# A two-layer hybrid decoder trunk on eight cores: every tile of the pre-feed-forward norm turned by DMA transposes

### What does this kernel compute?

```python
for l in range(2):
    hn = rms_norm(h, norm_mix[l])                      # D = 1024
    q, k, v, g_out, g_lr, xp, u, vv, gates = split(hn @ w_in[l])
    o = gla(q, k, v, logsigmoid(g_lr @ w_gk2 + b_gk) / 16)   # 4 heads, state 128 x 256
    A = (rms_norm(o) * silu(g_out)) @ w_br_a
    B = (windowed_mean(xp; 2, 4, 8, 16) - xp) mapped per group, scaled, @ w_br_b
    C = (gelu(u) * (tril(w_s) @ gelu(vv) + b_s)) @ w_br_c
    ga, gb, gc = sigmoid(gates)
    h = h + (ga * A + gb * B + gc * C) @ w_out[l]
    hn = rms_norm(h, norm_ffn[l])
    h = h + (relu(hn @ w_ff1[l]) ** 2) @ w_ff2[l]      # D_FF = 4096
y = rms_norm(h, norm_final)
```

### What does the change do?

The blocks have 3, 4, 4, 3 and 3 tiles instead of 3, 3, 3, 4 and 4. In `out_block` the norm of every tile is turned by a DMA transpose, where before only those of blocks 2 to 4 were (11 of 17 tiles in each layer). Four of the weight loads of the feed-forward (`b01`, `a10`, `a11`, `b10`) are not issued before tile 5 (the first two) or tile 16 (the last two) of `hn` has been turned. Loads of small constants wait for tile 5 of `hn` instead of a weight slot. The fusing of the pooling map into `w_br_b` moves from the head of the first gated block to between its branch A groups. The low-rank weight is loaded padded to 32 columns, so its memset is gone; the second half of the `v` weight is asked for at once. The scheduler's model of DMA is replaced by one with two queues that share the bandwidth.

```diff
-BLK = [(0, 3), (3, 3), (6, 3), (9, 4), (13, 4)]
+BLK = [(0, 3), (3, 4), (7, 4), (11, 3), (14, 3)]
...
-    w_glr = din("w_glr", [DEPTH, 128, KT, 16])
+    w_glr = din("w_glr", [DEPTH, 128, KT, 32])
...
+    # in the scheduler: coming / moving / landing, two DMA queues that share the bandwidth
+            while clock < upto and (coming or moving[3] or moving[4]):
+                y = moving[3][0][0].yields if moving[3] else 2.0
+                on = [(moving[3], y if moving[4] else 1.0), (moving[4], y / (y - 1.0) if moving[3] else 1.0)]
...
-                work = n.byts / (290.0 if e == 3 else 150.0 if dma_at[4] < 20000.0 else 245.0)
-                both = max(0.0, other - at0)
-                dma_at[e] = at0 + (both + work - both / 2 if work > both / 2 else work * 2)
-                fin = dma_at[e] + (3500.0 if e == 3 else 2500.0)
+                coming.append((s + occ, n.idx, e, n.byts / (300.0 if e == 3 else 265.0) + 100.0))
...
-    mkb = [24, 30, 36, 42, 50]
+    mkb = [24, 30, 38, 46, 52]
...
+        held = [hnB[NTILE - 1 if order[n][0][1] in ("a11", "b10") else 5]] if order[n][0][1] in ("b01", "a10", "a11", "b10") else []
-        record(POOL, fn, (), [b] + (first[2 * k:2 * k + 2] if n in (NSLOT, NSLOT + 1) else []), 900.0 * len(todo), 0.0, byts=byts)
+        record(POOL, fn, held, [b] + (first[2 * k:2 * k + 2] if n in (NSLOT, NSLOT + 1) else []), 900.0 * len(todo), 2000.0, byts=byts)
...
-        memset(wglr.t[:, :, :], 0.0, [wglr])
...
-        plq.dma(wglr.t[:, :, 0:16], w_glr[l], writes=[wglr])
+        plq.dma(wglr.t[:, :, :], w_glr[l], writes=[wglr])
...
-        spq.dma(bsp.t[:, :, :], b_sp[l:l + 1].broadcast_to([128, 4, 128]), writes=[bsp], after=[slots[6]])
+        spq.dma(bsp.t[:, :, :], b_sp[l:l + 1].broadcast_to([128, 4, 128]), writes=[bsp], after=[hnB[5]])
...
-                if n in (5, 15, 25):
+                if n in (7, 17, 27):
                     yield
...
-        if b == 0:
-            for g in range(4):
-                ps = psum()
-                pe_group([(ps.t[:, :], wpm.t[:, g, :], bbc[1][:, g, :], True, True)], [wpm, bbc[0]], [ps])
-                act(bbc[1][:, g, :], ps.t[:, :], AF.Copy, [ps], [bbc[0]])
+                if b == 0 and pi == 0 and m4 > 1:
+                    fuse(2 * m4 - 4)
+                    fuse(2 * m4 - 3)
...
-            norm_to_hn(t, hB[t].t[:, :], hH[t], hj, hx[t % 2], turn=b >= 2)
+            norm_to_hn(t, hB[t].t[:, :], hH[t], hj, hx[t % 2], turn=True)
...
-        if t == 6:
+        if t == 7:
             wget(0, "g1")
...
-            wget(0, "v0")
+            wget(0, "v1")
```

More of the change, by code:

```diff
@@ L1 @@
+import collections
 import numpy as np
@@ L143 @@
 class Node:
-    __slots__ = ("E", "fn", "reads", "writes", "late", "occ", "lat", "aset", "idx", "succ", "need", "rank", "tiles", "byts")
+    __slots__ = ("E", "fn", "reads", "writes", "late", "occ", "lat", "aset", "idx", "succ", "need", "rank", "tiles", "byts", "yields")
 def build_program():
@@ L199, in build_program, with record @@
     lift = [0]
-    def record(E, fn, reads, writes, occ, lat, late=(), aset=None, byts=0, after=()):
+    def record(E, fn, reads, writes, occ, lat, late=(), aset=None, byts=0, after=(), yields=2.0):
         n = Node()
@@ L204, in record @@
         n.occ, n.lat, n.aset, n.byts = occ, lat, aset, byts
+        n.yields = yields
         n.idx = len(nodes)
@@ L265, in lay_out @@
         aset = None
-        dma_at = [4000.0] * 5
+        clock = 4000.0
+        coming = []
+        moving = {3: collections.deque(), 4: collections.deque()}
+        landing = []
         order = []
@@ L270, in lay_out, with free_up @@
                 ready[num[id(n.E)]].append(n)
-        for _ in range(len(nodes)):
+        def free_up(n, fin):
+            for m in n.succ:
+                j = m.idx
+                t = fin + 250.0 if n.E is not PE or m.E is not PE else fin - n.lat
+                if t > rdy[j]:
+                    rdy[j] = t
+                need[j] -= 1
+                if need[j] == 0:
+                    ready[num[id(m.E)]].append(m)
+        while len(order) < len(nodes):
             while oldest < len(tiles_in_order) and id(tiles_in_order[oldest]) in opened:
@@ L306, in lay_out @@
                     best = pick
+            upto = best[1] if best is not None else 1e12
+            while clock < upto and (coming or moving[3] or moving[4]):
+                y = moving[3][0][0].yields if moving[3] else 2.0
+                on = [(moving[3], y if moving[4] else 1.0), (moving[4], y / (y - 1.0) if moving[3] else 1.0)]
+                on = [(q, r) for q, r in on if q]
+                to = min([upto] + [clock + q[0][1] * r for q, r in on] + ([max(clock, coming[0][0])] if coming else []))
+                for q, r in on:
+                    q[0][1] -= (to - clock) / r
+                    if q[0][1] < 1e-6:
+                        m = q.popleft()[0]
+                        landing.append((to + m.lat, m.idx))
+                        landing.sort()
+                clock = to
+                while coming and coming[0][0] <= clock:
+                    _, i, e, work = coming.pop(0)
+                    moving[e].append([nodes[i], work])
+                if landing and landing[0][0] < upto:
+                    upto = landing[0][0]
+            if landing and landing[0][0] <= upto:
+                at, i = landing.pop(0)
+                free_up(nodes[i], at)
+                continue
             assert best is not None, "no node can be placed"
@@ L317, in lay_out @@
             if n.byts:
-                at0 = max(dma_at[e], s + occ)
-                other = dma_at[7 - e]
-                work = n.byts / (290.0 if e == 3 else 150.0 if dma_at[4] < 20000.0 else 245.0)
-                both = max(0.0, other - at0)
-                dma_at[e] = at0 + (both + work - both / 2 if work > both / 2 else work * 2)
-                fin = dma_at[e] + (3500.0 if e == 3 else 2500.0)
+                coming.append((s + occ, n.idx, e, n.byts / (300.0 if e == 3 else 265.0) + 100.0))
+                coming.sort()
             for b in n.tiles:
@@ L336, in lay_out @@
             order.append(n)
[L337 to L344, removed]
+            if not n.byts:
+                free_up(n, fin)
         return max(free), order, kof
@@ L384, in dma @@
                 n *= s
-            if turn:
-                n *= 3
-            record(self.E, fn, reads, writes, 500.0 if self.E is SP else 900.0, 0.0, byts=n, after=after)
+            record(self.E, fn, reads, writes, 1250.0 if turn else 500.0 if self.E is SP else 900.0,
+                   2000.0, byts=n, after=after, yields=12.0 if turn else 3.0 if n == 262144 else 2.0)
         def all_toks(self):
@@ L720, in mix_consts @@
             ts(wpm.t[:, g, :], wpm.t[:, g, :], vec_t.t[:, V_PSC + l * 4 + g:V_PSC + l * 4 + g + 1], ALU.mult, [wpm, vec_t], [wpm])
-        spq.dma(bsp.t[:, :, :], b_sp[l:l + 1].broadcast_to([128, 4, 128]), writes=[bsp], after=[slots[6]])
+        spq.dma(bsp.t[:, :, :], b_sp[l:l + 1].broadcast_to([128, 4, 128]), writes=[bsp], after=[hnB[5]])
     def mix_prep(l):
         plq.dma(wsT.t[:, :, :], w_spT[l].rearrange("g s t -> s g t"), writes=[wsT], after=[slots[6]])
-        spq.dma(rep.t[:, :], rep_d[l], writes=[rep], after=[slots[6]])
+        spq.dma(rep.t[:, :], rep_d[l], writes=[rep], after=[hnB[5]])
         tt(wsT.t[:, :, :], wsT.t[:, :, :], cm.t[:, 0, :].unsqueeze(1).broadcast_to([128, 4, 128]), ALU.mult, [wsT, cm], [wsT])
@@ L1099, in gate_block, with fuse @@
         ga, ba, gb, bbc, gc = [wget(l, "%s%d" % (nm, hf)) for nm in ("ga", "ba", "gb", "bbc", "gc")]
-        if b == 0:
-            for g in range(4):
-                ps = psum()
-                pe_group([(ps.t[:, :], wpm.t[:, g, :], bbc[1][:, g, :], True, True)], [wpm, bbc[0]], [ps])
-                act(bbc[1][:, g, :], ps.t[:, :], AF.Copy, [ps], [bbc[0]])
+        def fuse(g):
+            ps = psum()
+            pe_group([(ps.t[:, :], wpm.t[:, g, :], bbc[1][:, g, :], True, True)], [wpm, bbc[0]], [ps])
+            act(bbc[1][:, g, :], ps.t[:, :], AF.Copy, [ps], [bbc[0]])
         for pi, (gw, sw, vw, ktn, src, k0) in enumerate(((ga, ba[0], ba[1], KT, hs, 0), (gb, bbc[0], bbc[1], 4, os_, 0), (gc, bbc[0], bbc[2], 4, os_, 4))):
@@ L1178, in build_program @@
     for t in range(NTILE):
-        if t == 6:
+        if t == 7:
             wget(0, "g1")
-        spq.dma(xt[t % 3].t[:, :], rows(x_p, x_s, t), writes=[xt[t % 3]], after=[slots[4]] if t > 5 else ())
+        spq.dma(xt[t % 3].t[:, :], rows(x_p, x_s, t), writes=[xt[t % 3]], after=[slots[4]] if t > 6 else ())
         if t == 0:
@@ L1274 @@
     gk2 = gk2.reshape(DEPTH, 128, 512)
-    glr = np.ascontiguousarray(f(w_in)[:, :, C_GLR:C_GLR + 16].reshape(DEPTH, KT, 128, 16).transpose(0, 2, 1, 3))
+    glr = np.zeros((DEPTH, 128, KT, 32), np.float32)
+    glr[:, :, :, 0:16] = f(w_in)[:, :, C_GLR:C_GLR + 16].reshape(DEPTH, KT, 128, 16).transpose(0, 2, 1, 3)
```

### What did one profiled run look like?

The page is one execution under the profiler, slowest core; times in us unless marked ns, Lnnn a source line. Parts: engine busy times, 40 slices in busy tenths (PEclk is TensorE's granted clock), DMA queues, the critical chain, the costliest instruction groups (busy, mean ns, idle before and its releaser), DMA issues.

```text
span 2380.2 us, 40912 instructions; the slowest of 8 cores (2371.6 to 2380.2 us)
## 1 busy us (share of the span) xinstructions
PE 2323.0 (98%) x13392; PEld 1236.5 (52%) x13392; DVE 1273.8 (54%) x2231; ACT 886.3 (37%) x1810; POOL 245.9 (10%) x266
## 2 busy tenths in 40 slices
PE   6899999999999999999999999999999999999998
PEld 4576555546445454545455555564554454545453
DVE  3787776444465444434567776744434644434355
ACT  3877753222233121212456678322222421211133
POOL 2123222000000000000012233200000000000000
PEclk9999999999999999999999999999999999999999
DMA  9554936154186040406492467451815642222112
GB/s 162 143 165 122 186 125 142 71 97 111 70 159 103 1 72 1 76 1 116 127 164 74 149 137 157 100 135 63 142 72 107 126 65 36 36 37 36 18 59 93
DMA packets 219415, 229.41 MB, mean 96 GB/s; under 512 B 54315, under 2 KB 203307, under 8 KB 216106
## 3 DMA queue, kind: packets, MB, share of 16 engines
q0 software_dynamic: 83584, 78.45, 23.8%
q1 hardware_dynamic: 135626, 148.35, 20.9%
HBM read 240.41 MB, written 55.05 MB: 124 GB/s over the span
## 4 chain that ended last, share of the span: by engine, by line
PE 91%; DVE 3%; issue 2%; ACT 2%; DMA 2%; POOL 0%; DVEq 0%; ACTq 0%; SPq 0%; POOLq 0%
PE ps L454 90%; DMA wring<-w_in 1%; PE ps L467 1%; DVE U L428 0%; DMA Sf<-sgla 0%; DVE Sf L428 0%; ACT rsg L417 0%; DVE tmp L428 0%; ACT L417 0%; ACT tmp L417 0%; DVE sqg L425 0%; DVE lv L815 0%; ACT Sb L417 0%; DVE pt L425 0%; ACT xj L417 0%
## 5 line engine op out<-in xcount | busy, mean ns | idle before, releaser
L454 PE MATMUL ps<-hn,wring 128*128 128x384 bf16 (+1 forms) x6400 | 1245.4, 347 | 7.8 <-DVE sgt L425 1.7
L454 PEld LDWEIGHTS ps<-hn,wring 128*128 128x128 bf16 x6400 | 621.6, 98 | 545.4 <-issue 13.4
L454 PE MATMUL ps<-wring,a 128*128 128x512 bf16 x2176 | 476.0, 379 | 0.2 <-DVE a L425 0.2
L417 ACT ACTIVATE rl<-ps 128x384 f32<-128x384 f32 (+1 forms) x320 | 169.9, 532 | 637.9 <-PE ps L454 522.2
L425 DVE TENSOR_TENSOR h<-h,ps 128x512 f32<-128x512 f32 x340 | 233.1, 687 | 277.1 <-PE ps L454 276.1
L454 PEld LDWEIGHTS ps<-wring,a 128*128 128x128 bf16 x2176 | 212.8, 98 | 255.1 <-issue 0.7
L425 DVE TENSOR_TENSOR a<-rl 128x384 bf16<-128x384 f32 (+1 forms) x320 | 194.9, 612 | 276.0 <-ACT rl L417 268.0
L417 ACT ACTIVATE sg<-ps 128x384 f32<-128x384 f32 (+1 forms) x240 | 127.9, 533 | 450.3 <-PE ps L454 322.3
L454 PE MATMUL ps<-wring,hn 128*128 128x256 bf16 (+1 forms) x1088 | 193.7, 330 | 12.2 <-DMA wring<-w_in 10.8
L425 DVE TENSOR_TENSOR tmp<-sg,ps 128x384 f32<-128x384 f32 (+1 forms) x160 | 97.3, 608 | 154.4 <-ACT sg L417 79.1
L454 PEld LDWEIGHTS ps<-wring,hn 128*128 128x128 bf16 x1088 | 105.2, 99 | 79.3 <-issue 15.3
(11 more groups left out here) (137 smaller groups left out, 1777.6 us busy)
## 6 DMA issues: line engine op xcount, KB each, us to landing
wring<-w_ff POOLq DMA_DIRECT2D x32, 1024.0 KB, 13.1
wring<-w_in POOLq DMA_DIRECT2D x28, 1024.0 KB, 16.1
Sf<-sgla SPq DMA_DIRECT2D x64, 256.0 KB, 3.7
gla_s<-Sf SPq DMA_DIRECT2D x64, 256.0 KB, 2.8
H4s<-H_d SPq DMA_DIRECT2D x12, 768.0 KB, 8.5
OBs<-OB_d SPq DMA_DIRECT2D x12, 768.0 KB, 5.0
h_d<-h SPq DMA_DIRECT2D x17, 512.0 KB, 2.7
h<-h_d SPq DMA_DIRECT2D x17, 512.0 KB, 9.9
```

The costliest lines, as they stand in the source:

```text
L417: op(ACT, lambda: nc.scalar.activation(out=now(out), in_=now(in_), func=func, **kw), reads, writes, occ, 125.0, SETS.get(func))
L454: inst = nc.tensor.matmul(now(m[0]), m[1], m[2], start=m[3], stop=m[4], **kw)
```

### How fast was the old version?

| | before |
|---|---|
| median of 3 runs | 2384.55 us (2382.8 to 2829.32) |
| profiled execution, own time | 2381.28 us |
| its span on the slowest core (5) | 2380.2 us |
| spans of the eight cores | 2371.6 to 2380.2 us |
| granted TensorE clock, all cores | 0.998 to 0.999 |
| TensorE busy | 2323.0 us (98%) |
| VectorE / ScalarE / GpSimd busy | 1273.8 / 886.3 / 245.9 us |
| moved by DMA | 229.41 MB, mean 96 GB/s |

### Faster or slower?

The kernel needs nearly the same time, 0.48% less.

The changed kernel takes 2371.7 us (median of 20 runs) against 2385.43 us before (median of 20). The ratio, taken only of executions in which neither die ran slower at a lower granted clock, is 0.9952, with a 95% interval of 0.994 to 0.9963: a gain of 11.4 us (8.8 to 14.3 us). The profiled execution took 2372.15 us.

The account below looks back on a forecast made before the run. The prediction took TensorE to bound the kernel wherever the main part of the change acts. From 2384.5 us it took 5.3 us for the transposes and 1 us for the rest, giving 2378 us, range 2370 to 2387 us.

Parts of the forecast that it names:

- the room of the range: Projections and recurrence: new block lengths and a new order may move the time 2 or 3 us, either way, per layer.
- The price of the transposes: Output projection, both layers: 12 groups of eight TensorE transposes go, at 0.44 us a group, a gain of 5.3 us.
- the long landing of a transpose hides: After the output projection: DMA transposes landing in 13.4 us at most hide, since the feed-forward reads them only afterwards.
- whatever is taken from TensorE comes off the time: Output projection: TensorE is busy for all 58.00 us, so anything taken from its stream there shortens the time.
- The reshuffling: Rest of the change, with matmul work unchanged: a gain of 1 us in total.
- a start bound by bytes that hardly change: First 36 us: TensorE busy for 14.47 us, DMA share at 1.00, so bytes bound it and hardly change.
- The strongest way to the other side: Output projection: `h` loads slowed by six more transposes cost 5 us per layer, recurrence loses 3 us; about 2391 us.

### Why was the prediction right, and where its steps failed?

The forecast was 2378 us (2370 to 2387 us) and no change beyond 2%; the kernel took 2371.7 us, ratio 0.9952. The gain, 11.4 us by the ratio, is nearly twice the forecast 6.3 us, and by the traces it has two causes of like size. The first stage of layer 0 ends 6.0 us sooner (first gated matmul at 373.4 instead of 379.4 us): TensorE has the same 345 us of work up to there, but stands idle for 26.5 instead of 33.8 us, in a program whose instructions were laid out in a new order. And each of the two output projections is 2.7 us shorter (58.5 instead of 61.2 us), because 96 TensorE transposes are gone.

That the time fell within the range is partly luck. One term was right, the other was five times too small, and the room of the range had been put on the projections and recurrence, 2 or 3 us either way in each layer, of which layer 0 moved by 6.0 us and layer 1 by 0.4 us. The result lies 1.7 us above the lower bound.

**The price of the transposes was right.** Twelve groups at 0.44 us, 5.3 us, against 5.4 us measured as the shortening of the two stages. Taking their spacing in the chain, and not the 219 ns that each is listed with (which would give 21 us), was what made the term right. With the transposes put back on TensorE and all else as changed, both stages were 61.2 us again. The whole kernel then took 0.9961 of before (0.9945 to 0.9977) against 0.9952, so the times by themselves do not resolve the 5.3 us; the stages do.

**That even the long landing of a transpose hides, because the feed-forward reads it later, was wrong for the turning by itself.** With the turning alone, in the old kernel, the time went up (ratio 1.0028). The stages shrank by 5.4 us, but TensorE then stood, in both layers, in the first pass of the feed-forward, and the two stretches behind the stages grew by 8.9 us. I had asked only when the data in `hn` is read. By the trace and the source, the binding deadline was that of the source buffer: the staging buffer of a transpose shares its memory with the first eviction buffer of the feed-forward, every fourth result was not evicted until the last transpose out of it had landed (ScalarE waited 5.21 us for it), and TensorE stood 2.65 us behind (1.8 to 5.4 us over the cores and layers). That the shared place is the cause is argued, not tested by moving it; that the turning alone costs time is measured. Two things made the last transpose late. One is the weight loads: a transpose landed 3.0 us after its issue on quiet DMA engines and 10.8 us after it next to two 1 MB weight loads. The other, since nothing else is left there, is the old order itself. Holding the four weight loads, still with the old blocks and model, brought the ratio to 1.0007, with 3.9 and 3.5 us of growth left, and at least 2.4 us of it on every core and in each layer, although on the core read closely the last transposes then landed in 3.0 to 3.4 us: with two staging buffers, VectorE could write each one only when the transpose out of it had landed. In the full change there is no growth (472.4 and 470.3 us). Which of its other parts placed the last transposes in time has no single answer: with only the blocks put back to the old ones, or only the model, there was no growth either. So the step that whatever is taken from TensorE comes off the time holds for the whole change, and not for the turning alone.

**The reshuffling, with a start bound by bytes that hardly change, was the mis-sized term.** The rest of the change was put at a gain of 1 us in total, 2 or 3 us either way in each layer. It measured 6.0 us in the first stage of layer 0, less 1.0 us given back in small parts elsewhere, so 5 us and not 1. Two things in it were mistaken. TensorE's work in the first 36 us was not fixed by the bytes: it rose from 19.3 to 23.7 us (medians of the cores), and on the slowest core its waits for pieces of the projection weights, over the whole execution, fell from 10.8 to 1.9 us. But that lead is not the gain by itself. With only the edits of the first loads, TensorE had 22.9 us of work there and the gates began 7.1 us later than before; with the two constants early again in the changed kernel's own order, it had 21.6 us and the gates began only 0.7 us later than in the changed kernel. The other is that the order in the 337 us that follow, where projections, recurrence, sample states and loads are interleaved, counts for more, and it reacts to small edits with large steps. Going back to the old model of DMA, which changes nothing but the order, put the gates 17 us later. Going back to early constants, with a new layout, put them 42 us later, of which the loads themselves are 0.7 us. Going back to the old blocks put them 20 us later, but there blocks and order changed together. In the worst order the last sample states were loaded at 288 us next to weight loads, took 19 us, and left TensorE at 0.71 us of work in 10 us and at a granted clock of 0.50. Two or three microseconds either way was much too narrow for the first stage: the same source with the dependency of two constant loads changed spans 42 us. For layer 1, whose recurrence moved by 0.4 us, it was wide enough.

What remains open: why the program laid out for this very combination is 6 us better in the first stage than the old one. That it is better is shown: three executions with TensorE in the new order reached the gates at 372.6 to 374.1 us, four with it in the old order at 379.4 to 382.4 us. The constants are not the reason, since holding them in the old order brought the gates no nearer (382.4 us), and releasing them in the new one moved the gates by 0.7 us. How much the earlier weight pieces, the new blocks and the mere order give is not shown, because no run gives one of them to the old order with nothing else moved.

The strongest way to the other side, a slower stream of `h` loads, did not occur; TensorE is busy for all 58.00 us of that stretch, although the DMA share there rose from 0.63 to 0.76.

### What carries over to other kernels?

Where a list scheduler orders the program, an edit's effect is the edit plus a new order, and the second can be far the larger (42 us against 0.7 us here); to measure the first, keep the order and move only what the edit moves. When work goes from a compute engine to a transfer, look for the deadline of the source buffer as well as that of the result, buffers that share its memory included, for the number of staging buffers, and for what else the DMA engines carry at that time. And price a small instruction on a full engine by the spacing of its neighbours in the chain.

### What did the runs show of the hardware that was not expected?

A DMA transpose of a 128 x 1024 bf16 tile landed 3.0 us after its issue on quiet DMA engines and 10.8 us after it beside two casting weight loads of 1 MB from the other queue, with the turning alone; in the changed kernel's slowest core the longest took 15.7 us, beside two such loads. A SyncE load of 256 KB of sample states, 3.6 us in the median of the changed kernel, took 19 us beside several such loads, with the constants early and a new layout. Both are transfers of a few hundred kilobytes at most, so in this kernel it was the neighbour and not their own size that set their time.
